# Hybrid attention block: the second pair's keys, the weight loads, the position bias and the reciprocal products are dealt out differently

**Profiler page.** One profiled execution on the slowest core, in us unless ns is written; L12 is line 12 of the kernel. 1 busy time (PEld: TensorE's weight loads), 2 busy tenths in 40 slices (PEclk: granted clock), 3 DMA queues, 4 the chain that ended last, 5 costly groups with the idle time before them and its releaser, 6 DMA issues.

```text
span 1164.5 us, 19881 instructions; the slowest of 8 cores (1148.6 to 1164.5 us)
## 1 busy us (share of the span) xinstructions
PE 996.1 (86%) x6160; PEld 491.7 (42%) x6160; DVE 414.4 (36%) x615; ACT 507.8 (44%) x764; POOL 346.9 (30%) x358
## 2 busy tenths in 40 slices
PE   2775899999775999968488998888889999999993
PEld 1442455556343555733143443333334444444441
DVE  2431323545321255434223334334322222222365
ACT  3742565443242644535245666555422222222464
POOL 1312323232425323235542111211253434333100
PEclk9878899999887999989689999999999999999997
DMA  9896345372443724951232132511540407010286
GB/s 200 259 137 116 84 92 95 74 126 75 89 91 80 139 73 81 133 98 34 71 69 54 35 58 49 92 38 29 92 73 1 55 1 100 10 19 1 79 282 236
DMA packets 101239, 102.46 MB, mean 88 GB/s; under 512 B 19216, under 2 KB 78608, under 8 KB 100624
## 3 DMA queue, kind: packets, MB, share of 16 engines
q1 hardware_dynamic: 45936, 70.78, 21.4%
q0 software_dynamic: 55200, 30.41, 20.7%
HBM read 110.19 MB, written 18.02 MB: 110 GB/s over the span
## 4 chain that ended last, share of the span: by engine, by line
PE 58%; DMA 19%; SPq 5%; POOL 5%; issue 5%; ACT 4%; DVE 3%; ACTq 0%; DVEq 0%; POOLq 0%
PE psall L428 28%; PE psall L347 20%; DMA xs<-x 3%; SPq L117 3%; PE psall L856 3%; PE psall L803 3%; DMA scrR<-multi 3%; DMA rp<-rpbg 2%; PE psall L1121 2%; DMA scrB<-rcB 2%; SPq L105 2%; POOL multi L722 2%; DMA accd<-scrA 2%; DMA ring<-w_in 2%; POOL accn L601 1%
## 5 line engine op out<-in xcount | busy, mean ns | idle before, releaser
L428 PE MATMUL psall<-hT,ring 128*128 128x512 bf16 x1536 | 379.1, 394 | 2.7 <-DVE stat L915 2.7
L428 PEld LDWEIGHTS psall<-hT,ring 128*128 128x128 bf16 x1536 | 145.0, 101 | 194.2 <-issue 58.0
L347 PE MATMUL psall<-hT,ring 128*128 128x512 bf16 x768 | 184.6, 384 | 1.4 <-DVE rcB L452 1.4
L1246 ACT ACTIVATE sg<-psall,mb_sb 128x512 f32<-128x512 f32 x96 | 66.2, 690 | 185.1 <-PE psall L347 179.3
L428 PE MATMUL psall<-ring,hT 128*128 128x256 bf16 x1024 | 134.0, 285 | 10.6 <-ACT multi L531 9.9
L1257 DVE TENSOR_TENSOR tt<-psall,sg 128x512 f32<-128x512 f32 x96 | 66.3, 692 | 185.8 <-ACT sg L1246 162.2
L428 PEld LDWEIGHTS psall<-ring,hT 128*128 128x128 bf16 x1024 | 108.8, 117 | 36.5 <-issue 16.6
L347 PEld LDWEIGHTS psall<-hT,ring 128*128 128x128 bf16 x768 | 75.7, 99 | 94.4 <-issue 5.5
L531 ACT ACTIVATE multi<-psall 128x512 f32<-128x512 f32 x96 | 56.3, 600 | 124.9 <-DMA scrR<-multi 66.3
L812 ACT ACTIVATE pA<-psall 128x896 bf16<-128x896 f32 (+1 forms) x80 | 78.1, 976 | 58.4 <-PE psall L803 55.3
L816 DVE TENSOR_TENSOR pA<-pA,multi 128x896 bf16<-128x896 bf16 (+1 forms) x80 | 60.9, 762 | 107.0 <-ACT pA L812 106.9
(11 more groups left out here) (109 smaller groups left out, 1098.0 us busy)
## 6 DMA issues: line engine op xcount, KB each, us to landing
ring<-w_in POOLq DMA_DIRECT2D x44, 512.0 KB, 8.9
TU<-scrR SPq DMA_DIRECT2D x48, 256.0 KB
xs<-x SPq DMA_DIRECT2D x16, 512.0 KB, 5.5
out<-on SPq DMA_DIRECT2D x16, 512.0 KB, 3.8
scrR<-multi SPq DMA_DIRECT2D x48, 128.0 KB
TU<-scrB SPq DMA_DIRECT2D x42, 128.0 KB, 2.9
accn<-x SPq DMA_DIRECT2D x8, 512.0 KB, 12.3
accd<-x SPq DMA_DIRECT2D x8, 512.0 KB, 8.4
```

The costliest lines, as they stand in the source:

```text
L347: m = pe.matmul(banks[bank_i][0:ncols, 0:n_], lhsT=wv[:, c, col0:col0 + ncols], rhs=r, start=(c == 0), stop=(c == nchunk - 1))
L428: m = pe.matmul(banks[bank][:, cols], lhsT=lhs_fn(c), rhs=rhs_fn(c), start=(c == 0), stop=(c == 7))
L1246: sch.op("act", lambda e: e.activation(out=sgs[b][:, :], in_=banks[b][:, :], func=AF.Sigmoid, bias=mb_sb[:, b * 8 + nch:b * 8 + nch + 1]), ...
```

**Old kernel.**

| | us |
|---|---|
| median of 3 runs | 1163.66 (1162.77 to 1165.53) |
| the profiled execution | 1165.81 |
| its span in the trace, slowest core (core 7) | 1164.5 |
| cores, shortest to longest span | 1148.6 to 1164.5 |

**Computes.**

```python
h = _rmsnorm(x, pre_norm[layer])
parts = jnp.split(h @ w_in[layer], split_at, axis=-1)
# A: three dilated window attentions (dilations 1, 4, 16), q and k rotated by position (_rope_partial),
#    combined by their softmax denominators
out_a = _merge_heads(jnp.sum(wts[..., None] * jnp.stack(outs, axis=0), axis=0).astype(x.dtype))
# B: neighbourhood attention on the 32 x 64 grid with a relative-position bias
out_b = _merge_heads(_neighbourhood_attention(q, k, v, na_rpb[layer]).astype(x.dtype))
# C: cross-attention into 256 memory tokens
out_c = _merge_heads(_cross_attention(q, k_m, v_m).astype(x.dtype))
y = (gates[:, :, 0] * ((out_a * jax.nn.silu(g_a)) @ w_branch_a[layer])
     + gates[:, :, 1] * ((out_b * jax.nn.silu(g_b)) @ w_branch_b[layer])
     + gates[:, :, 2] * ((out_c * jax.nn.silu(g_c)) @ w_branch_c[layer]))
y = y @ w_out[layer]
x = x + _rmsnorm(y, post_norm[layer])
```

**Patch.** The projection of keys of pair 1 (`qk_chunks(1, 1)`) leaves the first stretch for window 0, and eight value chunks of the second group take its place there; the other eight go into windows 0 and 1. The weight ring is opened in three steps (to 4, to 7, to all). The position bias has two tiles in place of one, loaded from window 10 on, each reloaded after its own use; four halves are made in window 11 in place of five. The rotated keys are built in `t1s[2]` in place of the bias tile, so the gate chunks have two `t1` tiles. The rotary steps lag by 6, 10 and 2 chunks in place of 5, 9 and 2. The reciprocal's events have gaps of 5, 9, 0 in place of 4, 6, 1; those of the last pair are split over blocks 0 and 1 of branch B.

```diff
-        rots = [multi[:, 11264:11776], rp[:, 0:256].bitcast(BF16)]
+        rps = [rp, es_.enter_context(sb("rp", [128, 448], F32))]
+        rots = [multi[:, 11264:11776], t1s[2][:, 0:256].bitcast(BF16)]
...
-        def qk_chunks(w, which, si=0, lags=(5, 9, 2)):
+        def qk_chunks(w, which, si=0, lags=(6, 10, 2)):
...
-                i1 = ring_next("t1", 3)
+                i1 = ring_next("t1", 2)
...
-        def ebr_load():
-            k_ = ecnt[0]
+        def ebr_load(k_):
             if k_ < 16:
                 h, i = k_ // 2, k_ % 2
-                sch.dma("sp", out=rp[:, :], in_=rpbg[:, h, 448 * i:448 * i + 448], writes=["rp"], semkey="rp")
+                sch.dma("sp", out=rps[i][:, :], in_=rpbg[:, h, 448 * i:448 * i + 448], writes=[("rp", i)],
+                        semkey="rp%d" % i)
...
             ecnt[0] += 1
-            ebr_load()
+            ebr_load(ecnt[0] + 1)
...
-        fill = v0[6] + v0[7]
+            for kp in range(8):
+                sch.inherit(("vA", 1, kp), "gbc", "gbm")
+        fill = v0[6] + v0[7] + qk_chunks(1, 0)
         also(fill, 0, alias2)
-        for w_ in range(2):
-            fill += qk_chunks(1, w_)
+        also(fill, 3, lambda: wq.allow(7))
+        v1 = [f_ for kp in range(8) for f_ in v_chunks(0, 1, 1, kp)]
+        fill += v1[:8]
+        more = [v1[8:12], v1[12:]]
...
-                wq.allow(len(specs), after=[("xs", 15 % NX)])
+                wq.allow(4, after=[("xs", 15 % NX)])
...
-                v_ = v_list(w)
+                v_ = v_list(w) if w > 1 else [[], more[1]][w]
                 dense = qk_chunks(w + 2, 0) + spread(v_[:4], ga[w][:len(ga[w]) // 2])
                 dense += qk_chunks(w + 2, 1) + spread(v_[4:], ga[w][len(ga[w]) // 2:])
                 if w == 0:
+                    dense = qk_chunks(1, 1) + ga[0] + qk_chunks(2, 0) + more[0] + qk_chunks(2, 1)
                     dense.insert(2, lambda: x_trans(16))
                     dense.insert(6, lambda: x_trans(17))
+                    also(dense, 9, lambda: wq.allow(len(specs)))
             elif w == 10:
                 dense = mem_ch[:4] + spread(mem_ch[4:16], ga[w])
+                dense.insert(6, lambda: ebr_load(0))
+                dense.insert(8, lambda: ebr_load(1))
             else:
-                sch.inherit("rp", ("rot", 1))
-                ebr_load()
                 dense = mem_ch[16:] + qk0B
-                for n in range(5):
-                    dense.insert(3 * n + 1, ebr_half)
+                for n in range(4):
+                    dense.insert(3 * n + 3, ebr_half)
...
-                fin_in(subs[w - 1][0], subs[w - 1][2], dense, lo_, 4, 6, 1)
+                fin_in(subs[w - 1][0], subs[w - 1][2], dense, lo_, 5, 9, 0)
...
-                for k_ in range(3 if gi else 2):
+                for k_ in range(3):
                     dense.insert(2 * k_ + 1, ebr_half)
             if gi == 0:
-                fin_in(1, 1, dense, (len(dense) + 6) // len(items) + 1, 1, 3, 0)
+                ev = fin_events(1, 1)
+                lo_ = (len(dense) + 2) // len(items) + 1
+                dense.insert(lo_, ev[0])
+                dense.insert(lo_ + 4, ev[1])
             if gi == 1:
+                for n_, f_ in enumerate(ev[2:]):
+                    dense.insert(2 * n_ + 2, f_)
+            if gi == 2:
                 alias_z((2, 3))
```

More of the change, by code:

```diff
@@ L716, in cm @@
                 return colm[:, m:m + 1, :].broadcast_to((128, n, 64))
-            rv = rp[:, :].rearrange("p (w q) -> p w q", w=7)
-            sch.op("act", lambda e: e.activation(out=rp[:, :], in_=rp[:, :], func=AF.Exp),
-                   reads=["rp"], writes=["rp"])
+            rv = rps[i][:, :].rearrange("p (w q) -> p w q", w=7)
+            sch.op("act", lambda e: e.activation(out=rps[i][:, :], in_=rps[i][:, :], func=AF.Exp),
+                   reads=[("rp", i)], writes=[("rp", i)])
             for (o0, n, i0, m) in ((0, 7, 0, 0), (15, 3, 4, 0), (14, 1, 3, 1)) if i == 0 else (
@@ L723, in ebr_half @@
                                                          in1=cm(m, n), op=ALU.mult),
-                       reads=["rp", "colm"], writes=old)
+                       reads=[("rp", i), "colm"], writes=old)
             ecnt[0] += 1
-            ebr_load()
+            ebr_load(ecnt[0] + 1)
         def also(lst, i, f_):
@@ L999, in build @@
                 sch.inherit(("za", c_, tb), *[("sqj", i) for i in range(4)])
-        for kp in range(8):
-            sch.inherit(("vA", 1, kp), "gbc", "gbm")
         mem_ch = [km_chunk(0), vm_chunk(0), km_chunk(1), vm_chunk(1)] + [f_ for kp in range(8) for f_ in vB_chunks(0, kp)]
@@ L1043, in build @@
         sch.inherit(("tX", 2), "ropeC")
+        sch.inherit(("t1", 2), ("rot", 1))
         FT = [(t2s[0], ("t2", 0), t2s[1], ("t2", 1)), (t1s[2], ("t1", 2), tXs[0], ("tX", 0)),
```

**Predicted.** TensorE was taken as the bound, with the same matmuls and only idle time to shrink: 1163.7 - 10 - 8 - 20 = about 1126 us, with 1106 to 1146 as the range.

**Outcome.** Run time went down by 3.2%.

The changed kernel takes 1126.28 us (median of 4 runs, 1123.36 to 1131.54) against 1163.39 us (1162.77 to 1165.53) of the kernel before: a ratio of 0.9683, 95% interval 0.9644 to 0.9722. The profiled span goes from 1164.5 to 1124.2 us.

A forecast was written before the change was run, and what follows sets the result against it.

The forecast's parts named there:

- the first stretch: Start of the kernel and window 0: two TensorE waits, 16.8 us together, of which 10 us were to go.
- windows 5 and 6: TensorE waits of 26.8 us behind DRAM round trips; later products and rotation were to save 8 us.
- from window 11 to the fourth block of branch B: Two tiles and early loads nearly hide ScalarE's 56.9 us bias wait; 20 of TensorE's 27.5 us were to go.
- two waits of TensorE: Window 11 to fourth block: TensorE's scores wait 16.5 and 11.0 us behind ScalarE; 20 of 27.5 us were to go.
- with the same matmuls only idle time can shrink: Whole kernel: TensorE does the same matmuls before and after, so only its idle time, in three stretches, can shrink.
- The products of the last pair's reciprocal: Window 11 to fourth block: products that blocked GpSimd move into the next block; part of the 20 us.
- TensorE's three waits: Windows 5 and 6: waits of 9.9, 8.7 and 8.2 us, 26.8 together; 8 us were to go.
- The counter-case: Both windows: products hold GpSimd about 11 us, later weight loads starve window 0; about 1170 us, slower at 0.06.
- the first wait: First stretch: TensorE waits 9.92 us for pair 0's rotated keys; it was to stay but get shorter.
- The second wait: First stretch: TensorE waits 6.92 us for a ScalarE eviction into the occupied staging tile; it was to mostly go.

**Why the prediction was right in its total and wrong in a part.**

The forecast was 1126 us and 1126.28 us was measured, but the three terms were -10 us for the first stretch, -8 for windows 5 and 6 and -20 from window 11 to the fourth block of branch B, where the stretches show +3.4, -12.7 and -27.2 (two later stretches, -3.3 and +3.5, cancel; they were not forecast and are not explained). That errors of opposite sign cancelled to within a microsecond is luck. All figures here are medians of 8 cores, from marks in the timelines, unless a core is named; "the sixth product" is the mark that closes the fourth block of branch B.

- **The main cause is the second tile for the position bias.** Before, one tile was loaded, exponentiated by ScalarE, multiplied by GpSimd and loaded again, so ScalarE stood 56.9 us before bias loads from 490 to 640 us, and TensorE's scores behind ScalarE. The stretch from window 11 to the sixth product went from 130.2 to 103.0 us. With the two tiles and the new deal of the bias table's halves (first load in window 10, four halves in window 11, three in each of four blocks) put alone into the kernel before it is 103.1 us; with that deal but one tile 126.5 us. So the second tile is worth 23.4 us, and the deal at most about 4. With one tile in the otherwise changed kernel the stretch is 118.8 us, so there the tile brings 15.8: the other edits are worth 7.7 us where the single tile still holds (which of them was not tried), and add nothing once there are two.
- **Its size was taken too small** (20 us) because only two waits of TensorE were counted, 27.5 us, and because it was held that with the same matmuls only idle time can shrink. On the slowest core TensorE's idle time in the stretch fell from 39.6 to 15.3 us, all its waits together, and its busy time for the same matmuls from 96.6 to 90.1 us, while the granted clock rose from 0.85 to 0.94, both means between the levels of 1.2 and 2.4 GHz. 24.3 + 6.5 = 30.8 us there.
- **The products of the last pair's reciprocal** were said to free GpSimd by moving one block on. With them put back alone, the stretch took 102.9 us against 103.0: nothing, beside two tiles.
- **Windows 5 and 6** (their waits end in window 7, so 5 to 7 are measured) were right in mechanism and too small: the rotation and the products stand later, past part of the round trips through DRAM for which GpSimd and VectorE, each working in program order, waited. With the old lags and gaps back, and all else changed, windows 5 to 7 take 117.8 us again against 104.7, and 117.4 before. I priced the shift at a microsecond for each chunk; TensorE's three waits fell by 10.6 us (26.8 to 16.2) on the slowest core. The counter-case, four products back to back stalling TensorE, did not come: the casts that stood among the products now stand ahead of them, and the wait of ScalarE's eviction behind them is gone. Lags and gaps were put back together, so their shares stay open.
- **The step that failed is the first stretch**: the change "holds back weight loads that share the DMA engines with the rotary round trip", so that the first wait "only gets shorter". They were let loose in three lots, and not held past the round trip (write to DRAM, read back, turn, write out) but into it: three are issued from 80.4 us, while the rotary rows of pair 0 travel, and five more from 125.9 us, just ahead of the write that frees the staging tile in window 0. The round trip of pair 0 went from 18.6 to 23.1 us, and on the slowest core the wait for its keys from 9.92 to 15.43 us. The second wait did go, as forecast, but two of 4.19 and 1.19 us came in window 0 and behind it.
- **What the lots cost** was measured on a second chip. With the weights in one lot and all else changed, the ratio to the kernel before is 0.9563 where the change has 0.9683 on the first chip; window 0 takes 38.7 us (45.3 changed) and window 2 begins at 178.1 us. On that chip two kernels with three lots begin window 2 at 192.2 and 190.9 us, and one with the first stretch of before at 188.8. So the lots cost 13 to 14 us there, and without them the rest of the change brings 10.7 up to window 2, about what was forecast. The moved keys are not all of that: with the old lags and gaps put back window 1 takes 34.0 us in place of 28.6 (on a third chip), so the later rotary steps have a share, which no run separates. Moved keys, later steps and lots together come to +2.1 and +3.4 us there, and to +3.4 on the first chip, where one lot was not run.

The Trainium skill ("DMA: Bandwidth & Descriptors", section "Queues, rings and completion order") says that a DMA engine takes turns between the queues it has work for, a packet at a time. The rows agree as far as they go: with five weight loads from another queue just ahead of it, the small write that frees the staging tile takes 7.9 us from its first issue to the next eviction, with one 4.4. No run shows the turns themselves.

**What to carry to other kernels.**

A tile that is loaded, used by two engines in turn and only then loaded again is a chain in which each waits for the other; a second tile, filled one use ahead, takes it off the path, and its price is best read from all the idle time of the bound engine in that stretch plus the clock, not from one or two of its waits. When transfers are delayed to keep the DMA engines free for a short round trip, look up when the round trip runs: a load let loose in the middle of it is worse than one finished long before. When several edits go in together, check each stretch against its own term; a total that fits can hide one that lost.

**What the runs showed that was not expected.**

- Spreading the weight loads made window 0 slower (45.3 us, and 46.8 and 47.9 on a second chip, against 38.7 there with the loads in one lot) although TensorE waits for no weights in it: the small write that frees a staging tile took 7.9 us in place of 4.4, and the engines behind it waited.
- Shortening waits gave back clock too: about a fifth of the gain from window 11 to the sixth product (6.5 of 30.8 us) is matmuls at a higher granted clock.
